# A new order of the attention steps beside the projections of a hybrid encoder layer

## Chip, cores and metric

One core of a Trainium2 chip runs the whole layer in one launch. The metric is the device time of one execution in microseconds (us); lower is better. Both kernels compute the same outputs with the same instructions; they differ in the order in which some of them stand.

## What is computed

One step of a layer for 1024 prompt tokens (16 chunks of 64) and 8 running streams of 16 new tokens over 512 cached positions. Cut to what matters here:

```
z = rmsnorm(x, g_pre) @ w_in                    # q k v, gates ga gb, indexer qi ki wi, conv bg cg hc
iscore = sum_h relu(qi_h . ki) * wi_h           # 16 indexer heads of 64, for each query and key
sel = top_k(iscore with later chunks at -inf)   # k = 256 (prompt), 132 (streams)
attn = softmax(q . k[sel]) @ v[sel]             # 8 query heads, 2 key heads of 128
conv = bg * conv3(cg * hc)
y = x + rmsnorm([attn * silu(ga), conv * silu(gb)] @ w_out, g_post)
```

No row is gathered: the selection becomes an additive mask (0 or -1e30) over all keys, and the softmax runs over all keys up to the query's own block.

## The kernel before

Tokens form two groups. Group A has prompt tokens 0 to 511 and the 128 stream tokens, group B prompt tokens 512 to 1023. The program runs four phases of matrix products on TensorE (PE) one after the other: the projection of A (line 1313), the projection of B (line 1389), the output product of A and that of B (both line 1427). Every fp32 product is made of three fp32r products: weights and activations are split into a high and a low part, and high*high, high*low, low*high are summed. The high part of a weight half (`w_hi`) is written by ScalarE (ACT, line 1602), the low part (`w_lo`) by GpSimd (POOL, line 1263) in these phases, and PE waits for both. Three halves fit in a ring, so a split is at most two halves ahead.

From the second phase on the work is cut in **slots**: a slot is an eighth of a weight tile, two steps of the contraction, six matmuls in the projection of B. Slots 488 to 975 are the projection of B, in the tile order key/indexer keys, k, v, `qi`, `q`, six `ga` gate tiles, then per convolution channel tile `cg`, `hc`, `bg`, `gb`, then the last two `ga`. Slots 976 to 1103 are the output product of A, the rest that of B. The attention is put between the slots as **steps**. Every engine runs its own share of a step at the step's slot, in program order, and waits on semaphores for the others. Blocks are of 128 queries: 0 to 3 lie in A, 4 to 7 in B, and `s` is all streams. The steps are:

- `IK` and `QI` load indexer keys and queries and split them; `HEAD` makes the scores of two indexer heads of a block: products on PE into two PSUM banks (line 1448), relu on ACT (line 1810), weighted sum into `isc` on VectorE (DVE, lines 2312 and 2315). The next-but-one product waits for that sum.
- `TK` is one round of the selection on DVE: `MAX8` finds the eight largest scores of each row (line 2327), `MATCH_REPLACE8` strikes them out (line 2328). A block of the prompt takes 32 rounds, the streams 17. The last round writes the mask (line 2332), which goes through DRAM. `isc` has two buffers, so the scores of a block wait until the selection of the block before last is done.
- `KK`, `VV`, `QQ` load and split the keys and values of one key head and the queries of one block, with the gate and the mask. `S` makes the logits of one query head: product on PE (line 1448), mask and row maximum on DVE (line 2399), Exp on ACT (line 1851), and the division on DVE (lines 2374 and 2376); `NRM` is the division of the fourth head. `PT` transposes the probabilities (PE line 1284, split on ACT and DVE) and multiplies them with the values (PE line 1497). `ZZ` multiplies with the gate and stores.
- `QS`, `IKS`, `HS`, `SEL`, `ISCS` are the streams' scores, `QQS`, `KS`, `SS`, `PS`, `VS`, `VT`, `ZS` their softmax.

Between the steps the convolution of a channel tile runs on DVE: `conv_input` when its `hc` tile is done (lines 2221 to 2223), `conv_taps` when its `bg` tile is done (lines 2199, 2201, 2232). They come every 32 slots, the input at slots 720, 752, 784 and so on, the taps eight slots later. ACT evaluates Silu on each `ga` tile (line 1754, at slots 664 to 704) and each `gb` tile (line 1767, every 32 slots from 736).

Where a step stands is set by the list `LINE` (line 315), the order of all steps but the selection rounds, and by `placement()` (line 351). It walks the slots, keeps a modelled clock for PE, ACT and DVE, and appends the next step of `LINE` to the slot as soon as its operands should be there (`ready`). Selection rounds fill what DVE time its model finds free (`rounds_until`). The loads of a step are issued by SyncE (SP), ten slots ahead, or later where a buffer comes free later. SP's queue holds all transfers in order, the weights' among them.

```
        while turn < len(LINE) and not SLOTS * OUT_A - 5 <= slot <= SLOTS * OUT_A:
            step = LINE[turn]
            if slot < spilled_at(step) + 3 or ready(step) > pe + 0.1 or pe - now > 3.5:
                break
            rounds_until(pe + {"HEAD": 1.2, "PT": 1.3, "S": 0.5, "ZZ": 0.75}.get(step[0], 0) + SLACK, slot)
            run(step)
```

Of the kernel before, what the change touches and what calls it, by code (L numbers as in the profile page):

```python
# [279 lines left out]
def index_steps(b):  # L280
    out = [("QI", b, 0)]
    for hp in range(IH // 2):
        out += [("HEAD", b, hp)]
        if hp == 2:
            out += [("QI", b, 1)]
    return out


def stream_index_steps():
    return [("QS",)] + [step for b in range(NB) for step in (("IKS", b), ("HS", b, 0), ("HS", b, 1), ("SEL", b))] + [("ISCS",)]  # L290


def softmax_steps(group, kv):
    blocks = range(4) if group == "A" else range(4, 8)
    out = [("KK", group, kv), ("QQ", blocks[0], kv), ("VV", group, kv)]
    for b in blocks:
        out += [("S", b, kv, h) for h in range(4)] + [("NRM", b, kv), ("PT", b, kv, 0)]
        if b != blocks[-1]:
            out += [("QQ", b + 1, kv)]
        out += [("PT", b, kv, j) for j in range(1, b + 1)] + [("ZZ", b, kv)]  # L300
    return out


def stream_softmax_steps():
    out = [("QQS",), ("KS", 0)]
    for b in range(NB):
        out += [("SS", b)] + ([("VT", b - 1)] if b else []) + ([("KS", b + 1)] if b + 1 < NB else []) + [("PS", b), ("VS", b)]
    return out + [("VT", NB - 1), ("ZS",)]


def round_steps(b):
    return [("TK", b, r) for r in range(ROUNDS_S if b == "s" else ROUNDS)]


LINE = ([("CHUNKS", 0), ("CHUNKS", 1), ("IK", "A", 2)] + index_steps(2) + index_steps(3) + stream_index_steps()
        + softmax_steps("A", 0) + [("IK", "B", 4)] + index_steps(4) + index_steps(5) + softmax_steps("A", 1)
        + [("IK", "B", 6)] + index_steps(6) + stream_softmax_steps() + index_steps(7) + softmax_steps("B", 0)
        + softmax_steps("B", 1))
SELECTED = [step for b in BLOCKS for step in round_steps(b)]


# [2346 lines left out]
```

## Time and profile before

| | us |
|---|---|
| three runs: median (lowest to highest) | 2130.9 (2130.01 to 2133.47) |
| the profiled execution: its own time | 2130.27 |
| its span, from the first to the last instruction | 2128.1 |
| PE busy | 2103.1 |
| DVE busy | 1563.6 |
| ACT busy | 859.1 |
| POOL busy | 455.8 |

The profile is of one execution, with times counted from the start of its span. Busy time is the union of an engine's instructions. Consecutive matmuls overlap: one takes 398 ns from start to end in the projection of B, but the next starts some 233 ns after it, so a wait of PE shows as a longer step between two starts, and only the part beyond the overlap shows as idle time.

### The profile page before, as it was taken

How to read it: one execution, taken by the hardware profiler on the slowest of the kernel's cores; microseconds unless marked ns; L12 is line 12 of the kernel's file. 1: busy time of each engine (PE TensorE's matmuls, PEld its weight loads, DVE VectorE, ACT ScalarE, POOL GpSimd, SP SyncE). 2: the span in 40 equal slices, each digit the busy share in tenths (PEclk: the TensorE clock that was granted, in tenths of full speed). 3: DMA queues.
4: the chain of work that ended last, by engine and by line, in shares of the span. 5: the costliest groups of instructions: out<-in, count | busy, mean ns of one | idle time of the engine just before them, and what ended most of it. 6: DMA issues, size and time to landing. Idle time of an engine off the chain costs nothing.

```text
span 2128.1 us, 29800 instructions
## 1 busy us (share of the span) xinstructions
PE 2103.1 (99%) x11365; PEld 1846.7 (87%) x11365; DVE 1563.6 (73%) x2348; ACT 859.1 (40%) x1232; POOL 455.8 (21%) x201
## 2 busy tenths in 40 slices
PE   9899999999999999999999999999999999999998
PEld 9899999999999998888887877787888888888886
DVE  8887778888888897989598888899985554152105
ACT  8453333333333454333455533442324543232222
POOL 0000000000000013333333333233342322443341
PEclk9999999999999999999999999999999999999999
DMA  7353322222322446544344555432322631467344
GB/s 270 127 177 123 115 105 86 88 94 89 112 87 86 161 158 146 157 141 142 110 136 136 126 165 160 137 106 101 101 91 95 207 128 66 144 205 274 123 168 168
DMA packets 169836, 287.76 MB, mean 135 GB/s; under 512 B 43616, under 2 KB 97888, under 8 KB 169568
## 3 DMA queue, kind: packets, MB, share of 16 engines
q1 hardware_dynamic: 169696, 285.86, 41.2%
q8 instruction: 91, 1.49, 0.3%
q14 instruction: 49, 0.40, 0.1%
HBM read 244.25 MB, written 41.56 MB: 134 GB/s over the span
## 4 chain that ended last, share of the span: by engine, by line
PE 87%; DVE 8%; ACT 2%; DMA 1%; issue 1%; SPq 0%; DVEq 0%; ACTq 0%
PE ps L1313 32%; PE ps L1389 27%; PE ps L1427 18%; PE ps L1448 5%; PE ps L1497 2%; PE ps L1284 2%; DVE isc L2328 1%; DVE top L2327 1%; DVE w_lo L1988 1%; PE ps L1565 1%; DVE act_parts L1988 1%; DVE xop L1988 1%; ACT w_hi L1602 0%; DVE isc L2315 0%; DMA msk<-z_mask 0%
## 5 line engine op out<-in xcount | busy, mean ns | idle before, releaser
L1263 POOL TENSOR_TENSOR w_lo<-w_raw,w_hi 128x1024 fp32r<-128x1024 f32 x186 | 453.2, 2437 | 1629.7 <-ACT w_hi L1602 1629.6
L1313 PE MATMUL ps<-xop,w_hi 128*128 128x320 f32 x3440 | 761.4, 310 | 6.5 <-DVE xop L1988 3.5
L1389 PE MATMUL ps<-act_parts,w_hi 128*128 128x512 f32 x1952 | 619.0, 398 | 0.0
L1602 ACT ACTIVATE w_hi<-w_raw 128x1024 fp32r<-128x1024 f32 x345 | 365.2, 1059 | 618.7 <-PE ps L1427 206.0
L1313 PEld LDWEIGHTS ps<-xop,w_hi 128*128 128x128 f32 x3440 | 578.2, 189 | 7.9 <-issue 6.9
L1313 PE MATMUL ps<-xop,w_lo 128*128 128x320 f32 x1720 | 532.9, 310 | 0.0
L1389 PEld LDWEIGHTS ps<-act_parts,w_hi 128*128 128x128 f32 x1952 | 361.4, 188 | 81.6 <-issue 1.8
L1389 PE MATMUL ps<-act_parts,w_lo 128*128 128x512 f32 x976 | 385.1, 395 | 0.0
L1427 PE MATMUL ps<-w_hi,act_parts 128*128 128x512 f32 x1024 | 334.1, 397 | 0.0
L1313 PEld LDWEIGHTS ps<-xop,w_lo 128*128 128x128 f32 x1720 | 324.9, 189 | 0.0
L1988 DVE TENSOR_TENSOR w_lo<-w_raw,w_hi 128x1024 fp32r<-128x1024 f32 x159 | 193.8, 1220 | 57.0 <-ACT w_hi L1602 54.9
L1427 PEld LDWEIGHTS ps<-w_hi,act_parts 128*128 128x128 f32 x1024 | 192.8, 188 | 46.5
L1389 PEld LDWEIGHTS ps<-act_parts,w_lo 128*128 128x128 f32 x976 | 183.3, 188 | 44.1
L1427 PE MATMUL ps<-w_lo,act_parts 128*128 128x512 f32 x512 | 202.8, 396 | 0.0
L2327 DVE MAX8 top<-isc 128x8 f32<-128x384 f32 (+6 forms) x209 | 183.0, 875 | 5.7 <-DVE nat L2265 0.2
L2328 DVE MATCH_REPLACE8 isc<-top,isc 128x384 f32<-128x384 f32 (+6 forms) x209 | 180.0, 861 | 0.0
L2151 DVE TENSOR_TENSOR ev<-ev,ps 128x320 f32<-128x320 f32 x232 | 104.5, 483 | 70.0 <-PE ps L1313 54.4
L1427 PEld LDWEIGHTS ps<-w_lo,act_parts 128*128 128x128 f32 x512 | 96.4, 188 | 22.9
L2315 DVE SCALAR_TENSOR_TENSOR isc<-ps,wi_nat,isc 128x384 f32<-128x384 f32 (+5 forms) x90 | 85.6, 951 | 29.5 <-ACT ps L1810 21.6
L1810 ACT ACTIVATE ps<-ps 128x384 f32<-128x384 f32 (+5 forms) x96 | 67.3, 740 | 90.4 <-PE ps L1448 90.4
L1602 ACT ACTIVATE w_hi<-w_sum 128x1024 fp32r<-128x1024 f32 x58 | 61.3, 1057 | 100.0 <-PE ps L1313 98.4
L1988 DVE TENSOR_TENSOR pt_lo<-ps,pt_hi 128x512 fp32r<-128x512 f32 x72 | 49.8, 691 | 69.0 <-ACT pt_hi L1602 67.5
(213 smaller groups left out, 1989.3 us busy)
## 6 DMA issues: line engine op xcount, KB each, us to landing
w_raw<-in_w_in SPq DMA_DIRECT2D x244, 512.0 KB, 4.8
w_raw<-in_w_out SPq DMA_DIRECT2D x72, 512.0 KB, 4.7
conv<-in_x_prompt SPq DMA_DIRECT2D x17, 512.0 KB, 6.7
conv<-z_mix SPq DMA_DIRECT2D x28, 256.0 KB, 3.6
qraw<-z_qi SPq DMA_DIRECT2D x24, 256.0 KB, 4.5
x<-in_x_a SPq DMA_DIRECT2D x8, 640.0 KB, 10.9
fin_x<-in_x_prompt SPq DMA_DIRECT2D x10, 512.0 KB, 8.0
qraw<-z_q SPq DMA_DIRECT2D x16, 256.0 KB, 3.0
```

The source lines that it names most:

```text
L1263: nc.gpsimd.tensor_tensor(w_lo[:, r], weight_source(h), w_hi[:, r].bitcast(F32), ALU.subtract).then_inc(sem_w_lo, 1)
L1313: last = nc.tensor.matmul(ps[:, bank, 0:HALF_A], wt[:, o % RING, k], xop[:, u, part, k], start=(start and k == 0 and wt is w_hi and part = ...
L1389: last = nc.tensor.matmul(ps[:, bank, 0:T_B], wt[:, r, k % 8], a[:, k], start=(k == 0 and wt is w_hi and a is act_hi), stop=(k == KT - 1 a ...
L1427: last = nc.tensor.matmul(out_place(pair, i), a, out_weights(wt, h)[:, k], start=(kk == 0 and part == 0), stop=(kk == KT - 1 and part == 2))
L1448: last = nc.tensor.matmul(ps[:, bank + x, 0:c], lhs, rhs[:, c * x:c * (x + 1)], start=(i == 0), stop=(i == len(operands) - 1))
L1602: return nc.scalar.activation(out, in_, ACT.Copy)
L1810: nc.scalar.activation(v, v, ACT.Relu, scale=(ID * IH * 1.0) ** -0.5).then_inc(sem_relu, 1)
L1988: return nc.vector.tensor_tensor(out, x, hi.bitcast(F32), ALU.subtract)
L2151: nc.vector.tensor_tensor(out, out, ps[:, BANK[p, i], 0:HALF_A], op).then_inc(sem_cmb, 1)
L2315: ins = nc.vector.scalar_tensor_tensor(out=like(isc), in0=v, scalar=wi, in1=like(isc), op0=ALU.mult, op1=ALU.add)
L2327: link(nc.vector.max(top8[:], isc[:, 0:w]))
L2328: link(nc.vector.match_replace(isc[:, 0:w], top8[:], isc[:, 0:w], NEG_TAKEN))
```

## The change

Only the list `LINE` differs. Before, the softmax of the first key head of group A came after the streams' scores, and that of the second key head after the scores of block 5. Now the scores of blocks 4 and 5 come first, then the softmax of the first key head, and the softmax of the second key head comes after the scores of block 7. All steps, their instructions and their buffers are the same.

```diff
 LINE = ([("CHUNKS", 0), ("CHUNKS", 1), ("IK", "A", 2)] + index_steps(2) + index_steps(3) + stream_index_steps()
-        + softmax_steps("A", 0) + [("IK", "B", 4)] + index_steps(4) + index_steps(5) + softmax_steps("A", 1)
-        + [("IK", "B", 6)] + index_steps(6) + stream_softmax_steps() + index_steps(7) + softmax_steps("B", 0)
-        + softmax_steps("B", 1))
+        + [("IK", "B", 4)] + index_steps(4) + index_steps(5) + softmax_steps("A", 0)
+        + [("IK", "B", 6)] + index_steps(6) + stream_softmax_steps() + index_steps(7) + softmax_steps("A", 1)
+        + softmax_steps("B", 0) + softmax_steps("B", 1))
```

The planner turns this into slots (first to last of each piece; `softmax A0` is the first key head of group A, and so on):

| piece | before | now |
|---|---|---|
| streams' scores | 527 to 577 | the same |
| softmax A0 | 577 to 626 | 639 to 687 |
| scores of 4, of 5 | 629 to 643, 646 to 663 | 604 to 619, 622 to 639 |
| softmax A1 | 663 to 711 | 789 to 837 |
| scores of 6 | 715 to 731 | 691 to 705 |
| streams' softmax | 731 to 794 | 705 to 771 |
| scores of 7 | 796 to 812 | 773 to 789 |
| softmax B0, up to block 6's logits | 812 to 876 | 837 to 876 |
| selection of 6, of 7 | 776 to 859, 861 to 933 | 747 to 842, 852 to 930 |
| softmax B0, the rest | to 964 | to 963 |
| softmax B1 | 984 to 1041 | the same |

Three places show how instructions move. The first is ACT in the softmax of block 1, second key head of group A. `F,stat<-F,stat 128x256` is Exp on one query head (`x4`: all four), `ev<-ps` with a table load ahead of it is Silu on a `ga` tile, `pt_hi` belongs to the transpose. Before:

```order
L1851 ACT_TABLE_LOAD
L1851 ACTIVATE F,stat<-F,stat 128x256 x3
L1754 ACT_TABLE_LOAD
L1754 ACTIVATE ev<-ps 128x512
L1602 ACTIVATE w_hi<-w_raw 128x1024
L1851 ACT_TABLE_LOAD
L1851 ACTIVATE F,stat<-F,stat 128x256
L1602 ACTIVATE pt_hi<-ps 128x512
```

Now:

```order
L1851 ACT_TABLE_LOAD
L1851 ACTIVATE F,stat<-F,stat 128x256 x4
L1602 ACTIVATE conv<-ps 128x512
L1602 ACTIVATE w_hi<-w_raw 128x1024
L1602 ACTIVATE pt_hi<-ps 128x512
```

The Silu, its table load and the load back to Exp are no longer between the third and the fourth head. Over the whole program ACT has 30 table loads before and 24 now.

The second place is DVE at the end of the scores of block 6 (`isc` rows of 896) before, with the convolution (`conv`) among them:

```order
L1988 TENSOR_TENSOR qv<-qraw,qv 64x1024
L2221 COPY conv<-u_prev 128x2
L2222 TENSOR_TENSOR conv<-ps,conv 128x512
L2223 COPY cs_p<-conv 128x2
L2315 SCALAR_TENSOR_TENSOR isc<-ps,wi_nat,isc 128x896 x2
L2327 MAX top<-isc 128x8
L2328 MATCH_REPLACE isc<-top,isc 128x768
L2315 SCALAR_TENSOR_TENSOR isc<-ps,wi_nat,isc 128x896 x2
```

Now the scores of block 6 have no convolution among them, and those of block 7 (rows of 1024) meet a `conv_input`, but no taps:

```order
L2315 SCALAR_TENSOR_TENSOR isc<-ps,wi_nat,isc 128x1024 x2
L2221 COPY conv<-u_prev 128x2
L2222 TENSOR_TENSOR conv<-ps,conv 128x512
L2223 COPY cs_p<-conv 128x2
L2315 SCALAR_TENSOR_TENSOR isc<-ps,wi_nat,isc 128x1024 x2
L2327 MAX top<-isc 128x8
L2328 MATCH_REPLACE isc<-top,isc 128x896
```

So block 7 now has the place that block 6 had.

The third place is SP's queue ahead of the scores of block 4: `z_qi<-ev` stores the last `qi` tile of group B, `qraw<-z_qi` loads the block's indexer queries from it. Before, 13 rows of other work stood between the two. Now:

```order
L939 DMA z_qi<-ev 128x512 [waits ev_rdy0]
L885 DMA w_raw<-in_w_in 128x1024 [waits w_lo]
L985 DMA qraw<-z_qi 64x8x128 [waits qq_lo,qi_lo,ss_pe,ev_out1,ev_out0]
L985 DMA qraw<-z_qi 64x8x128
L885 DMA w_raw<-in_w_in 128x1024 [waits w_lo]
```

The load follows the store directly, and waits for it (`ev_out0`).

## Rows read from the trace of the kernel before

**Rows 1.** The page: span, TensorE's busy time and granted clock (tenths, 40 slices)
```profile
span 2128.1 us, 29800 instructions
...
PE 2103.1 (99%) x11365; PEld 1846.7 (87%) x11365; DVE 1563.6 (73%) x2348; ACT 859.1 (40%) x1232; POOL 455.8 (21%) x201
...
PEclk9999999999999999999999999999999999999999
```

**Rows 2.** Busy times by stretch: window, length, PE, PEld, DVE, ACT, POOL, clock, DMA
```profile
938.50:1645.00 706.50, 703.85 (x3352) 568.37 (x3351) 595.03 (x980) 301.62 (x428) 236.35 (x97) 1.00 0.40 124
```

**Rows 3.** Chain of waits, a stretch of the projection of B: start, length, what
```profile
1513.17 82.60 PE ps L1389 x354
```

**Rows 4.** Waits of PE over the span: us in total, times, longest
```profile
PE ps L1347 <- DVE gbc L2112: 3.8, 1, 3.8
```

**Rows 5.** PE in time order at four waits: start, length, instruction, idle before
```profile
1133.02 0.40 PE L1389 MATMUL ps<-act_parts,w_lo 128*128 128x512 f32 x1
1134.65 0.66 PE L1284 MATMUL ps<-ident,F 128*128 128x128 f32 x4 [1.24 <-DVE F L2376]
...
1214.47 0.37 PE L1448 MATMUL ps<-keys_lo,qv 128*128 128x448 f32 x1
1214.95 0.47 PE L1448 MATMUL ps<-keys_hi,qv 128*128 128x448 f32 x1
...
1228.72 0.40 PE L1389 MATMUL ps<-act_parts,w_lo 128*128 128x512 f32 x1
1229.62 0.44 PE L1448 MATMUL ps<-keys_hi,qv 128*128 128x448 f32 x1 [0.50 <-DVE isc L2315]
...
1486.20 0.50 PE L1497 MATMUL ps<-pt_lo,qv 128*128 128x512 f32 x1 [0.38 <-DVE pt_lo L1988]
```

**Rows 6.** ACT in time order ahead of the first of these waits
```profile
1128.87 1.28 ACT L1754 ACT_TABLE_LOAD   x1
1130.17 0.60 ACT L1754 ACTIVATE ev<-ps 128x512 f32<-128x512 f32 x1
1130.94 1.06 ACT L1602 ACTIVATE w_hi<-w_raw 128x1024 fp32r<-128x1024 f32 x1 [0.17 <-ACT ev L1754]
1132.02 1.28 ACT L1851 ACT_TABLE_LOAD   x1
1133.31 0.51 ACT L1851 ACTIVATE F<-F,stat 128x256 f32<-128x256 f32 x1
```

**Rows 7.** DVE in time order within the scores of block 6
```profile
1209.23 2.25 DVE L2221 COPY conv<-u_prev 128x2 f32<-128x2 f32 x1
...
1212.11 0.17 DVE L2223 COPY cs_p<-conv 128x2 f32<-128x2 f32 x1
...
1223.54 2.27 DVE L2199 TENSOR_SCALAR conv<-conv,wcv 128x512 f32<-128x512 f32 x1
```

**Rows 8.** ACT's groups, 938.5 to 1645: busy us, mean ns, idle us before, releaser
```profile
L1602 ACT ACTIVATE w_hi<-w_raw 128x1024 fp32r<-128x1024 f32 x97 | 102.6, 1058 | 117.6 <-PE ps L1389 111.6 <-ACT ev L1754 2.9 <-ACT conv L1602 1.7
```

**Rows 9.** DMA issues of the span: transfer, count, KB each, median us to landing
```profile
qraw<-z_qi SPq DMA_DIRECT2D x24, 256.0 KB, 4.5
...
z_qi<-ev SPq DMA_DIRECT2D x8, 256.0 KB, 3.1
```

**Rows 10.** Groups of ACT and DVE, 785 to 1660: the splits of indexer queries
```profile
L1602 ACT ACTIVATE qv<-qraw 128x1024 fp32r<-128x1024 f32 x12 | 12.7, 1056 | 4.1 <-PE ps L1497 4.1
...
L1988 DVE TENSOR_TENSOR qv<-qraw,qv 64x1024 fp32r<-64x1024 f32 x12 | 14.8, 1235 | 0.4
```

**Rows 11.** Chain of waits and PE in time order ahead of softmax B1
```profile
1666.66 8.53 DMA z_ga<-ev
...
1681.82 0.41 PE L1448 MATMUL ps<-keys_hi,q_hi 128*128 128x320 f32 x1 [0.88 <-DVE q_lo L1988]
```

**Rows 12.** Busy times by stretch near the start; columns as in rows 2
```profile
70.00:73.00 3.00, 0.12 (x1) 0.00 (x0) 2.38 (x10) 1.83 (x3) 0.00 (x0) 1.00 0.16 15
...
73.00:80.00 7.00, 6.08 (x25) 6.08 (x26) 6.72 (x14) 2.42 (x3) 0.00 (x0) 0.51 0.18 68
```

## Prediction

> **What bounds the kernel now.** The page comes first: TensorE is busy for 2103.1 us of a span of 2128.1, in every part of it at full granted clock by the tenths shown, while ACT and DVE have room [rows 1]. So the end is set by the number of matmuls and by the moments in which PE waits, and the change adds and removes no matmul. The next view is the busy time by stretch, over the part that the change touches: from slot 577, where the first key head of group A starts, to slot 963, where both orders meet again. It begins at 938.5 us and ends at 1645.0. PE is busy for 703.85 of its 706.50 us [rows 2]. All idle time that a new order could win there is 2.65 us, plus what the overlap of consecutive matmuls hides at each wait. The chain of waits says the same from the other side: where no step stands between the slots, 354 matmuls take 82.60 us, 1.40 us for the six of a slot, on PE alone [rows 3].
>
> What is left is to see where those 2.65 us lie. PE in time order shows the waits [rows 5]. A step between two starts is some 0.23 us in the projection and some 0.20 in a product with 448 columns; what goes beyond is lost.
>
> - At 1133.02 the step is 1.63 us, a loss of 1.40: a transpose waits for probabilities of block 1, second key head of group A.
> - At 1214.47 it is 0.48, a loss of 0.28, and at 1228.72 it is 0.90, a loss of 0.67. Both are scores of block 6, waiting for DVE.
> - At 1486.20 PE was idle for 0.38 us, waiting for the low part of a transposed tile in the softmax of the first key head of group B.
>
> **The change part by part.** The softmax of the first key head moves 62 slots back, the second 126, the scores of blocks 4 to 7 and the streams' softmax come 23 to 26 slots earlier. Products, reductions, selection rounds and loads are the same in number and shape; POOL's queue does not change. That work costs nothing more, as long as each engine has it done when PE comes to it. The sum is therefore one of waits that go and waits that come.
>
> *Softmax A1 leaves the gate tiles.* Ahead of the wait of 1.40 us, ACT had done three of four Exps, then loaded a table (1.28), evaluated Silu (0.60), split a weight half (1.06), loaded the table for Exp again (1.28), and only then ran the fourth Exp at 1133.31 [rows 6]. Now the Silu of that block stands elsewhere, the four Exps are together, and the transposes come at the same distance. The first key head does come among gate tiles, but its blocks 0 and 1 are done before the Silus load tables, and no Silu splits the four Exps of its blocks 2 and 3. A plain copy and a weight split between Exps cost 0.60 and 1.06, which is 2.56 less than with the two loads, more than the 1.40 of the wait. I take all of it: **minus 1.40**. The bounds are 0 and 1.40.
>
> *Scores of block 6 leave the convolution.* Its first DVE instruction took 2.25 us for two columns where a like copy took 0.17, the first one of the taps 2.27 [rows 7]. Now these scores end at slot 705, ahead of the first input at 720. **Minus 0.95** (0.28 and 0.67); bounds 0 and 0.95.
>
> *Scores of block 7 meet an input.* Nearest is the same place in block 6, a loss of 0.28 [rows 5]; the taps, which cost 0.67 there, come at slot 792, after the last head at 789. **Plus 0.28**, between 0 and 0.67.
>
> *Scores of block 4 meet the streams' selection* (to slot 614) on DVE, which they had to themselves before. Block 5 ran beside the selection of block 4 without a wait of its own in the rows, so I take the smallest loss seen in scores, **plus 0.28**, between 0 and 0.67.
>
> *The second key head and block 4 of group B now meet the taps* of slots 792, 824 and 856, where before blocks 4 and 5 did. I leave the 0.38 us as it is: nothing, between minus 0.38 and plus 0.67.
>
> *SP's queue.* The loads of the moved steps keep their distances, except in one place: the queries of block 4 are now loaded right behind the store of the tile that they come from, and SP waits in between, with weight loads queued behind. That tile is evacuated at slot 592, the first scores stand behind slot 604: 13 slots of 1.40, or 18.2 us. In that time come the evacuation (0.60, as the Silu in rows 6, the same shape), the store (3.1), the load (4.5) and the two splits (1.06 and 1.24), 10.5 us together with nothing for issue [rows 9, 10]. Some 7.7 us are spare, which also cover the weights behind the wait, since four halves are loaded ahead. No cost, unless the transfers are late (a rival below).
>
> *The end.* What the title of the change speaks of, the second key head as filler while the last selection runs, moves nothing behind it. The last selection ends three slots earlier, the logits of block 7 wait for it as before, and from slot 984 on every step has its old slot. Nothing that waits in rows 11 changes.
>
> Sum: -1.40 - 0.95 + 0.28 + 0.28 = -1.79 us. The profiled execution took 2130.27, 0.63 below the median of the runs shown, so 2128.5 for its like and **2129.1** against the median: 0.08% less. A measurement of this kernel can tell about 0.2%, or 4.3 us, from no change.
>
> **A rule against the rows.** Each table load took 1.28 us, and the Silu behind it began 0.02 us after its end [rows 6]. ACT waited 111.6 us for PE ahead of the weight splits of the stretch [rows 8], so loads saved are waiting time gained: nothing in the sum but the one wait above. The Trainium skill, ScalarE: Activation LUTs, section "What ACT_TABLE_LOAD costs", gives 1283 ns for the load, which the trace agrees with, and some 1380 ns of drain beside it, which the trace does not show here. An estimate by that page would be 2.66 us for each switch, 16 us for the six that go, if ACT set the pace.
>
> **The rivals.**
>
> 1. *The waits only move.* Every stretch of attention has its conflict with the convolution, and what block 6 loses another step takes up: the second key head at slots 792 and 824, block 7 at 784. For it: the long first instruction of the convolution comes every 32 slots wherever the steps stand. Against it: the largest wait, 1.40, came from Silu and not from there. Then -1.79 becomes something between -0.4 and +1, and the time 2130.5 to 2132.
> 2. *Slower: the queries of block 4 come late.* A store like this one, of a gate tile ahead of softmax B1, took 8.53 us to land when the queues were full, and PE then waited 0.88 us [rows 11]. If both transfers took so long, the chain above would be 20.0 us against 18.2. It decides at 7.7 us more than the medians. With a little more on top PE would stand as long as it did in its longest wait, 3.8 us [rows 4], and there the granted clock fell: 1.00 from 70 to 73 us, 0.51 from 73 to 80 with PE back at work [rows 12], which is the lower of its two levels, 1.2 GHz, and cost about half of those 7 us, 3.4. That makes 7.2 us: 2129.1 + 7.2 = 2136. Against it: nothing but weights and small stores is in the queues at slots 592 to 600, and the medians leave 7.7 us.
> 3. *Faster: ACT sets the pace after all.* Six loads of 1.28 us fewer would be 7.7 us: 2123. Against it are the 111.6 us that ACT waited for PE, and the 2.65 us of idle time, which no order can undercut.
> 4. *The change does not do what its words say*, keep work for the last selection. As worked out, that is so and costs nothing; it is part of the forecast.
>
> **How the numbers follow.** The forecast has a chance of 0.58, waits that only move 0.29, late queries (or another wait over 4 us) 0.08, faster by more than 0.2% 0.05. The first two are within 0.2%: **same 0.87, faster 0.05, slower 0.08**. The range takes in both. Its low end is 2126.7: all 2.65 us of idle time gone from 2130.9, with what the overlap hides at four waits (0.16 each, 1.40 less 1.24 at the first), and the 0.9 us that the lowest run lies below the median. Its high end is 2133.0: the second case at 2132 and one more wait of the size of rows 11.
>
> **What would show it.** In the profile after: PE busy unchanged within 1 us; the step of 1.63 us gone, transposes of both key heads of group A waiting for nothing; scores of block 6 without a wait, block 7 with one of some 0.3 us at the input of slot 784; 24 table loads; the output product as before. The forecast is wrong if PE's busy time changes by more than 2 us, if a single wait in the stretch exceeds 3 us, or if the granted clock falls there.

## The result: slower by 0.14%, and the profile after

| | before | after |
|---|---|---|
| median (22 runs each), us | 2129.98 | 2133.31 |
| lowest to highest | 2128.78 to 2133.47 | 2131.82 to 2135.88 |
| profiled execution: own time, span | 2130.27, 2128.1 | 2132.45, 2130.3 |

The ratio is 1.0014, interval 1.0008 to 1.0019: 3.3 us slower by the medians, where 0.08% faster was forecast. The time lies 0.3 us above the range. The two profiled executions differ by 2.2 us, so the profiles hold two thirds of what the medians show. The page of the new kernel, against [rows 1]:

```profile
span 2130.3 us, 29793 instructions
...
PE 2103.7 (99%) x11365; PEld 1846.2 (87%) x11365; DVE 1574.0 (74%) x2348; ACT 851.8 (40%) x1226; POOL 458.0 (21%) x201
...
PEclk9999999999999999999999999999999999999999
```

PE has the same work and the same clock. DVE is 10.4 us busier with the same 2348 instructions: some of them take longer now, and that is the first trace to follow. The second is in the waits of PE (us in total, times, longest; `issue` means that the profile shows no releaser), here those of the softmax from group A on:

```profile
PE ps L1497 <- DVE pt_lo L1988: 2.4, 3, 1.5
PE ps L1448 <- issue: 1.6, 2, 0.9
...
PE ps L1497 <- ACT pt_hi L1602: 0.7, 1, 0.7
...
PE ps L1448 <- DVE q_lo L1988: 0.3, 1, 0.3
```

From 938.5 to 1335 us PE has no idle time left, so the waits of [rows 5] at 1133.02 and 1228.72 are gone. Nearly all that came instead lies behind 1390 us. PE in time order at its three main places (start, length, instruction, idle before):

```profile
1394.65 0.39 PE L1389 MATMUL ps<-act_parts,w_lo 128*128 128x512 f32 x1
1395.73 0.47 PE L1448 MATMUL ps<-keys_hi,q_hi 128*128 128x512 f32 x1 [0.69 <-issue]
...
1461.50 0.39 PE L1389 MATMUL ps<-act_parts,w_lo 128*128 128x512 f32 x1
1462.77 0.41 PE L1448 MATMUL ps<-keys_hi,q_hi 128*128 128x384 f32 x1 [0.88 <-issue]
...
1481.26 0.50 PE L1497 MATMUL ps<-pt_lo,qv 128*128 128x512 f32 x1 [1.51 <-DVE pt_lo L1988]
...
1484.52 0.49 PE L1497 MATMUL ps<-pt_lo,qv 128*128 128x512 f32 x1 [0.46 <-DVE pt_lo L1988]
...
1487.70 0.50 PE L1497 MATMUL ps<-pt_lo,qv 128*128 128x512 f32 x1 [0.39 <-DVE pt_lo L1988]
```

Behind the step at 1394.65 (slot 824) come the first logits of block 3, second key head of A; behind the one at 1461.50 (slot 859) the first of block 5, first key head of B; the other three are the transposed tiles of block 5's probabilities (slots 867 to 869). In the same way I compared every step between two starts of matmuls with the median step of its kind, and added up by slots what lies above it. This is a working of mine from all starts, in us; small tiles always show some, and the projection of A is left out. The first and the last row hold the same steps in both kernels and differ by 0.5 and 0.6, which is about what the working can tell:

| slots | before | after | what stands there now |
|---|---|---|---|
| up to 577 | 4.4 | 4.9 | streams' scores |
| 577 to 705 | 4.4 | 2.3 | scores of 4 to 6, softmax A0 |
| 705 to 790 | 15.2 | 15.5 | streams' softmax, scores of 7 |
| 790 to 843 | 3.7 | 3.4 | softmax A1, start of B0 |
| 843 to 876 | 1.7 | 5.4 | B0, blocks 4 and 5; selection of 7 |
| 877 to 976 | 1.8 | 3.1 | B0, blocks 6 and 7 |
| output products | 3.3 | 2.7 | B1 |

The scores of block 6, which stood at slots 715 to 731 before, have changed rows, so the second and third row belong together: 1.8 us were gained in slots 577 to 790, where gains were forecast. In slots 843 to 976, the softmax of the first key head of group B, 5.0 were lost, most of it within 34 slots.

What happens there is seen on DVE and POOL, in time order, around PE's wait of 1.51. DVE, after:

```profile
1476.31 1.21 DVE L2328 MATCH_REPLACE8 isc<-top,isc 128x1024 f32<-128x1024 f32 x1
1477.55 2.81 DVE L2242 TENSOR_TENSOR ev<-conv 128x512 f32<-128x512 f32 x1
1480.51 0.69 DVE L1988 TENSOR_TENSOR pt_lo<-ps,pt_hi 128x512 fp32r<-128x512 f32 x1
1481.12 2.75 DVE L1988 TENSOR_TENSOR q_lo<-qraw,q_hi 128x512 fp32r<-128x512 f32 x1
1483.79 0.68 DVE L1988 TENSOR_TENSOR pt_lo<-ps,pt_hi 128x512 fp32r<-128x512 f32 x1
```

POOL, after:

```profile
1477.43 2.38 POOL L1263 TENSOR_TENSOR w_lo<-w_raw,w_hi 128x1024 fp32r<-128x1024 f32 x1 [5.77 <-ACT w_hi L1602]
1480.93 2.38 POOL L1263 TENSOR_TENSOR w_lo<-w_raw,w_hi 128x1024 fp32r<-128x1024 f32 x1 [1.12 <-ACT w_hi L1602]
```

The same work in the kernel before, DVE:

```profile
1477.99 0.88 DVE L2242 TENSOR_TENSOR ev<-conv 128x512 f32<-128x512 f32 x1
...
1481.66 0.69 DVE L1988 TENSOR_TENSOR q_lo<-qraw,q_hi 128x512 fp32r<-128x512 f32 x1
```

And POOL, before:

```profile
1475.91 2.41 POOL L1263 TENSOR_TENSOR w_lo<-w_raw,w_hi 128x1024 fp32r<-128x1024 f32 x1 [3.91 <-ACT w_hi L1602]
1483.07 2.39 POOL L1263 TENSOR_TENSOR w_lo<-w_raw,w_hi 128x1024 fp32r<-128x1024 f32 x1 [4.75 <-ACT w_hi L1602]
```

`ev<-conv` is the product of the convolution with its gate, `q_lo<-qraw,q_hi` the split of the next block's queries. Both read two operands in SBUF, the on-chip memory. A weight split of POOL began 0.12 us ahead of the first and 0.19 ahead of the second, and each ended 0.55 us after that split did (1480.36 against 1479.81, 1483.87 against 1483.31). In the kernel before, the gate product began 0.33 us ahead of the end of a split and took 0.88, and the query split fell between two of them and took 0.69. `pt_lo`, which reads one operand from PSUM, takes 0.68 to 0.69 in all its 72 places. So the reading is: POOL's split holds these DVE instructions until it ends, the `pt_lo` behind them is late, and PE waits for it. The two splits begin 7.16 us apart before and 3.50 after. ACT writes `w_hi` ahead of each, and came to the first of them only behind an Exp, a table load and a Silu (1474.23 to 1476.12); that this brings the splits together is read from the order and not tested.

DVE is not fuller than it was. Its busy time in the 53.6 us around the place (length, then PE, PEld, DVE, ACT, POOL, clock, DMA), before and after:

```profile
1444.30:1497.90 53.60, 53.21 (x240) 42.47 (x238) 50.67 (x65) 14.75 (x18) 19.90 (x9) 1.00 0.25 83
1444.30:1497.90 53.60, 50.36 (x240) 40.63 (x240) 49.84 (x68) 19.70 (x30) 14.39 (x6) 1.00 0.19 64
```

It had 50.67 us of work there before and has 49.84 now, in both full of selection rounds. Before, PE waited for a `pt_lo` once, for 0.38 us. What differs is that two instructions take 2.81 and 2.75 us in place of 0.88 and 0.69.

The two waits that the profile puts down to nothing (`issue`) come from DVE as well. The first logits of a block wait for `zat`, the last step (`ZZ`, line 2416) of the block before, and at both places PE began 0.31 us after it ended. DVE ahead of the two, after:

```profile
1386.10 2.89 DVE L1988 TENSOR_TENSOR q_lo<-qraw,q_hi 128x512 fp32r<-128x512 f32 x1
...
1394.73 0.69 DVE L2416 TENSOR_TENSOR zat<-ps,sga 128x512 f32<-128x512 f32 x1
...
1456.92 2.33 DVE L2199 TENSOR_SCALAR conv<-conv,wcv 128x512 f32<-128x512 f32 x1
...
1461.77 0.69 DVE L2416 TENSOR_TENSOR zat<-ps,sga 128x512 f32<-128x512 f32 x1 [0.21 <-DVE conv L2232]
```

And POOL:

```profile
1386.04 2.40 POOL L1263 TENSOR_TENSOR w_lo<-w_raw,w_hi 128x1024 fp32r<-128x1024 f32 x1 [3.05 <-ACT w_hi L1602]
...
1456.56 2.41 POOL L1263 TENSOR_TENSOR w_lo<-w_raw,w_hi 128x1024 fp32r<-128x1024 f32 x1 [6.60 <-ACT w_hi L1602]
```

The first `zat` stands behind a held query split and two rounds, the second, that of block 4, behind all the taps of slot 856, the first of which is held.

The Trainium skill has this as a rule, SBUF — State Buffer, section "Who interferes with whom": a DVE instruction with two SBUF inputs contends with a GpSimd instruction that reads SBUF, and whichever is issued first has the pair of SBUF ports that the two engines share for its whole length. The trace agrees, with 2.81 us against 0.88.

### The profile page after: what moved, and what is told of

The parts are those of the page before. It is cut to its first block, busy times and chain, and to the rows that moved or that the text cites. A ratio compares the mean times of both kernels' runs of the same rounds, so it can differ in the third digit from the quotient of the medians.

```text
span 2130.3 us, 29793 instructions
## 1 busy us (share of the span) xinstructions
PE 2103.7 (99%) x11365; PEld 1846.2 (87%) x11365; DVE 1574.0 (74%) x2348; ACT 851.8 (40%) x1226; POOL 458.0 (21%) x201
## 4 chain that ended last, share of the span: by engine, by line
PE 84%; DVE 10%; ACT 2%; SPq 2%; DMA 1%; issue 1%; DVEq 0%; ACTq 0%
PE ps L1313 31%; PE ps L1389 24%; PE ps L1427 18%; PE ps L1448 5%; PE ps L1497 2%; DVE isc L2328 2%; DVE top L2327 2%; PE ps L1284 2%; DVE w_lo L1988 1%; SPq L993 1%; PE ps L1565 1%; DVE act_parts L1988 1%; DVE xop L1988 1%; DVE ev L2242 0%; ACT w_hi L1602 0%
## 6 DMA issues: line engine op xcount, KB each, us to landing
x<-in_x_a SPq DMA_DIRECT2D x8, 640.0 KB, 10.4
```

## Experiments

The theories: **H**, holds by POOL, where DVE is full, make the loss; **F**, DVE is full there by itself, since the selection of block 7 now starts at slot 852 and not at 861; **O**, one half of the new order is bad in itself. In the recorded expectations H is theory 1 (port), F theory 2 (rounds), and theory 3 is the case of O that blames the second key head. The ratio is to the kernel before, run beside it on the same chip; the change itself was run with the result alone, and a difference to it is one of medians from two series of runs. The kernel before had medians of 2129.95 to 2130.35 us in all four series.

| kernel | median us (runs) | ratio, interval | DVE, POOL busy us |
|---|---|---|---|
| the change, for comparison | 2133.31 (22) | 1.0014, 1.0008 to 1.0019 | 1574.0, 458.0 |
| first part of the change alone | 2129.66 (11) | 0.9996, 0.9987 to 1.0004 | 1560.3, 458.7 |
| second part alone | 2130.22 (11) | 0.9999, 0.9991 to 1.0008 | 1572.2, 458.5 |
| change, POOL's splits cut in two | 2124.43 (8) | 0.9971, 0.9961 to 0.9982 | 1537.2, 498.0 |
| change, last selection held back | 2127.36 (11) | 0.9984, 0.9976 to 0.9993 | 1563.3, 458.2 |
| before, splits cut in two | 2127.15 (11) | 0.9985, 0.9977 to 0.9994 | 1545.2, 498.3 |
| change, splits cut in four | 2124.15 (6) | 0.9969, 0.9958 to 0.9981 | 1516.3, 569.5 |
| change, cut in two and held back | 2123.83 (6) | 0.9968, 0.9956 to 0.9980 | 1530.8, 498.0 |
| first part, cut in two | 2126.18 (11) | 0.9980, 0.9971 to 0.9988 | 1535.2, 497.8 |
| change, ten splits cut in two | 2129.40 (11) | 0.9998, 0.9990 to 1.0007 | 1570.8, 461.0 |
| change, cut in four and held back | 2124.09 (9) | 0.9973, 0.9963 to 0.9983 | 1512.3, 565.9 |

**Each half of the order by itself.** The first part: scores of 4 and 5 ahead of any softmax, but both key heads of A directly behind them. Against the kernel before:

```diff
-        + softmax_steps("A", 0) + [("IK", "B", 4)] + index_steps(4) + index_steps(5) + softmax_steps("A", 1)
+        + [("IK", "B", 4)] + index_steps(4) + index_steps(5) + softmax_steps("A", 0) + softmax_steps("A", 1)
```

> The first part of the change alone: scores of blocks 4 and 5 ahead of any softmax, but the second key head of group A directly behind the first. Theory 1 (port): VectorE instructions that read two SBUF operands, or copy in SBUF, are held until GpSimd's running weight split ends; where such holds fall behind the second key head of group A and at the softmax of blocks 4 and 5 of group B, TensorE waits. Softmax B0 lies at slots 846 to 875 here as in the change (843 to 872), so waits of 2 to 4 us stay there and the time is 2132 to 2134. Theory 2 (rounds): the rounds of the last selection among the transposes make the low parts late; they begin at slot 843, so the same place costs as much. Theory 3 (second key head): its place at slots 789 to 837 beside the taps costs the time; here it lies at 693 to 734 beside the gate tiles, and the time is that of before, 2130.

The second part: the first key head ahead of the scores of 4 as before, the second key head behind those of 7. Against the change, as are the edits that follow unless said otherwise:

```diff
-        + [("IK", "B", 4)] + index_steps(4) + index_steps(5) + softmax_steps("A", 0)
+        + softmax_steps("A", 0) + [("IK", "B", 4)] + index_steps(4) + index_steps(5)
```

> The second part alone: the first key head where it was before, the second behind the scores of block 7 (slots 802 to 843), softmax B0 at 851 to 881. Theories 1 and 2: waits at the softmax of blocks 4 and 5 as large as in the change, but at other slots, 2132 to 2134. Theory 3: as slow as the change, 2133, with the waits in the second key head. If the early scores of blocks 4 and 5 are what costs: 2130.

Neither differs from the kernel before (2130.34 here), so every expectation that foresaw a loss missed: those of theories 1 and 2 in both runs, and that of theory 3 in the second. The second part has the second key head within seven slots of where the change has it (802 to 844 against 796 to 837), so keeping it for the last selection is not what costs, and O falls. The slots as such don't make the loss either. In the first part the logits of block 5 begin at slot 863, four behind the change, and the last selection begins at 843, but the gate product and the query split each begin while no split runs, and are not held:

```profile
1480.89 0.69 DVE L2242 TENSOR_TENSOR ev<-conv 128x512 f32<-128x512 f32 x1
...
1484.91 0.68 DVE L1988 TENSOR_TENSOR q_lo<-qraw,q_hi 128x512 fp32r<-128x512 f32 x1
```

So the new order loses where its two halves together let these instructions meet POOL's splits. It is a matter of fractions of a microsecond: the gate product above began 0.26 us before a split did (1481.15).

**The holds shortened everywhere.** POOL's split of a weight half as two instructions on half of it each, with the signal after the last.

```diff
-                nc.gpsimd.tensor_tensor(w_lo[:, r], weight_source(h), w_hi[:, r].bitcast(F32), ALU.subtract
-                                        ).then_inc(sem_w_lo, 1)
+                for c in range(2):
+                    k = slice(4 * c, 4 * (c + 1))
+                    last = nc.gpsimd.tensor_tensor(w_lo[:, r, k], weight_source(h)[:, k], w_hi[:, r, k].bitcast(F32),
+                                                   ALU.subtract)
+                last.then_inc(sem_w_lo, 1)
```

> The change, with each of GpSimd's weight splits cut into two instructions of half the size. Theory 1 (port): a hold lasts at most about 1.2 us in place of 2.4; the gate product and the query split in block 5 of group B fall from 2.8 us to 1.8 or less, the wait of 1.7 us to under 0.8, and the time falls by 1.5 to 3 us against the change, to 2130.5 to 2132. Theory 2 (rounds): the waits stay within 0.3 us of what they were, 2133.

The change becomes 8.9 us faster, and faster than before, where 1.5 to 3 was expected. POOL's group of splits in this kernel (count | busy us, mean ns | idle before), whose lines are numbered three higher:

```profile
L1265 POOL TENSOR_TENSOR w_lo<-w_raw,w_hi 128x512 fp32r<-128x512 f32 x372 | 495.4, 1353 | 1581.9 <-ACT w_hi L1605 1581.9
```

It costs POOL 40 us more, of which it has plenty, and frees 36.8 us of DVE. The same place on DVE:

```profile
1473.10 1.72 DVE L2245 TENSOR_TENSOR ev<-conv 128x512 f32<-128x512 f32 x1
1474.96 0.69 DVE L1991 TENSOR_TENSOR pt_lo<-ps,pt_hi 128x512 fp32r<-128x512 f32 x1
1475.57 0.94 DVE L1991 TENSOR_TENSOR q_lo<-qraw,q_hi 128x512 fp32r<-128x512 f32 x1
...
1478.54 1.21 DVE L2331 MATCH_REPLACE8 isc<-top,isc 128x1024 f32<-128x1024 f32 x1
```

And POOL beside it, two splits to a row:

```profile
1472.97 3.00 POOL L1265 TENSOR_TENSOR w_lo<-w_raw,w_hi 128x512 fp32r<-128x512 f32 x2 [4.20 <-ACT w_hi L1605]
1477.60 2.55 POOL L1265 TENSOR_TENSOR w_lo<-w_raw,w_hi 128x512 fp32r<-128x512 f32 x2 [1.62 <-ACT w_hi L1605]
```

The gate product now waits for one piece, and the next DVE instruction gets in between. A round of the selection (1478.54) is not held at all: it takes 1.21 us beside a split as it did without one. In the stretch one wait of PE is left, of 0.7 us, the one at slot 859; the one at slot 824 is gone, with the query split ahead of it at 0.68. The loss above usual steps in slots 843 to 876 falls from 5.4 to 2.1; the rest of the gain is spread over other stretches. That speaks for H, but a cut of all splits helps everywhere, so this run alone does not say what the change lost.

**The full DVE removed.** The planner puts no round of block 7's selection before slot 873, where block 5 is done.

```diff
-            if opened not in done or dve + round_time(step) > time:
+            if opened not in done or dve + round_time(step) > time or (step[1] == 7 and slot < 873):
```

> The change, with no round of the last selection before slot 873, so that none stands beside blocks 4 and 5 of group B; it then ends 16 slots later and the softmax of block 7, first key head, 19 slots later, up to slot 981. Theory 2 (rounds): the waits at slots 860 to 870, 3.9 us together, shrink below 1 us and the time falls by 2 to 3.5 us if the later end costs nothing. Theory 1 (port): the gate product and the query split still fall on two weight splits in a row, and the wait of 1.7 us shrinks by less than half.

DVE in time order there:

```profile
1473.13 0.68 DVE L1988 TENSOR_TENSOR q_lo<-qraw,q_hi 128x512 fp32r<-128x512 f32 x1
1476.67 0.69 DVE L1988 TENSOR_TENSOR pt_lo<-ps,pt_hi 128x512 fp32r<-128x512 f32 x1 [2.86 <-ACT pt_hi L1602]
1477.28 1.90 DVE L2242 TENSOR_TENSOR ev<-conv 128x512 f32<-128x512 f32 x1
1479.32 0.69 DVE L1988 TENSOR_TENSOR pt_lo<-ps,pt_hi 128x512 fp32r<-128x512 f32 x1
```

The gate product is still held for a microsecond, but DVE has idle time between the transposes now, the `pt_lo` behind the gate product is in time, and PE does not wait: the only wait left in the stretch is that of 0.7 us at slot 824, and the loss in slots 843 to 876 is 1.1. The selection of block 7 ends 16 slots later (946) and the second key head of B begins two slots later, which costs nothing that shows. Theory 2 had the direction and theory 1 missed, but the time fell by 6.0 us, where 2 to 3.5 was expected: the loss in slots 877 to 976 went down as well, by some 1.8. The run does not separate H from F, since it moves the query split as well, which now begins beside no split and takes 0.68. What it does show is a held gate product (1.90) that costs PE nothing where DVE has room. With the rows above, where a full DVE cost PE 0.38 us in the kernel before, it suggests that the loss needs both: instructions held by POOL, and a DVE without room to catch up.

**The ten splits of that place.** Only the splits issued at slots 840 to 879 are cut in two.

```diff
-                nc.gpsimd.tensor_tensor(w_lo[:, r], weight_source(h), w_hi[:, r].bitcast(F32), ALU.subtract
...
+                cuts = 2 if 840 <= 4 * (h - OPS_A) + 8 * NP - 8 < 880 else 1
+                for c in range(cuts):
+                    k = slice(8 // cuts * c, 8 // cuts * (c + 1))
```

> The change, with only the ten weight splits issued at slots 840 to 879 cut in two, of the 122 in the projection of B. If the loss of the change is made there by holds upon a full VectorE, these ten win most of what is lost at slots 843 to 876 (5.39 us beyond the usual steps in the change, 2.05 with all splits cut) and leave the rest: 3 to 4 us off the change, 2129.5 to 2130.5. If cutting helps everywhere alike, ten of 122 give 0.7 us: 2132.5.

Ten of 186 splits take the ratio from 1.0014 to 0.9998, 0.16% or 3.4 us, which by the two intervals I estimate as 1 to 6 us. The loss in slots 843 to 876 falls from 5.4 to 2.0, which is 3.4 as well. The gate product and the query split are held for less, with their lines numbered four higher:

```profile
1476.19 1.72 DVE L2246 TENSOR_TENSOR ev<-conv 128x512 f32<-128x512 f32 x1
...
1478.66 0.94 DVE L1992 TENSOR_TENSOR q_lo<-qraw,q_hi 128x512 fp32r<-128x512 f32 x1
```

None of PE's waits in the stretch is for a `pt_lo` any more:

```profile
PE ps L1452 <- issue: 1.4, 2, 0.7
PE ps L1501 <- ACT pt_hi L1606: 0.5, 1, 0.5
```

This run ties the result to its cause: the added loss of slots 843 to 876 is in these holds. F by itself falls, since DVE has the same rounds in the same place. It does not bring back the gain forecast. The wait at slot 824 stays, whose split is not among the ten, and so does the loss in slots 877 to 976 (3.0 us against 1.8 before). At slot 859 0.68 us of the 0.88 stay too: there the two pieces hold two taps in turn, for 1.22 and 1.67 us, where the whole split held one for 2.33 and the next took 0.75.

**What the order is worth without the holds.** The cut in two, in the kernel before and in the first part alone.

```diff
-                nc.gpsimd.tensor_tensor(w_lo[:, r], weight_source(h), w_hi[:, r].bitcast(F32), ALU.subtract
...
+                for c in range(2):
+                    k = slice(4 * c, 4 * (c + 1))
...
```

In the kernel before:

> The kernel before, with each of GpSimd's weight splits in two instructions. If the holds make TensorE wait in every order, the order of before gains too, by the part of its waits that lie behind holds (block 6 beside the convolution 1.2 us, softmax B0 1.3 us, the first slots of the projection of B 1 us): 2126 to 2128, still 2 us or more above the change with the same split (2124.4), because the wait of 1.4 us from the gate tiles' table loads stays. If the new order only suffered from holds, and the old one does not, it stays at 2130.

In the first part alone:

> The first part of the change alone, with the weight splits in two. Its waits beyond those at every order are some 4 us, half of them behind holds: 2124 to 2126. If the order of the second key head matters without holds, it differs from the change with the same split (2124.4) by over 1.5 us.

The kernel before gains 3.2 us from it, the first part 3.5, the change 8.9. The first part comes 0.2 us above what was expected of it. With short holds the change is thus 2.7 us faster than the old order (2124.43 against 2127.15), for which I estimate 0 to 6 us from the two intervals: the sign is likely, the size is rough. The first part is 1.0 faster than the old order, which the intervals can't tell from nothing.

**Combined.** Four pieces in place of two; two pieces with the selection held back; four pieces with it.

```diff
-                nc.gpsimd.tensor_tensor(w_lo[:, r], weight_source(h), w_hi[:, r].bitcast(F32), ALU.subtract
...
+                for c in range(4):
+                    k = slice(2 * c, 2 * (c + 1))
...
```

> The change, with the weight splits in four instructions. Port: a hold lasts at most some 0.7 us; the waits left at slots 860 to 870 come from the rounds and the taps themselves, about 1 us, and the time is 2123 to 2124.5. If cutting the splits helps by something other than the length of a hold (a later start, fewer holds), four pieces are no better than two, or worse by their overhead.

```diff
+            if opened not in done or dve + round_time(step) > time or (step[1] == 7 and slot < 873):
...
+                for c in range(2):
+                    k = slice(4 * c, 4 * (c + 1))
...
```

> The change, with the weight splits in two and no round of the last selection before slot 873. Each alone took 8.9 and 6.0 us off the change, and both act on the same waits at slots 843 to 876. If a wait needs a full VectorE and a hold together, the two do not add up: 2122 to 2124. If they were independent causes they would add: 2118.5.

```diff
+            if opened not in done or dve + round_time(step) > time or (step[1] == 7 and slot < 873):
...
+                cuts = 4
+                for c in range(cuts):
+                    k = slice(8 // cuts * c, 8 // cuts * (c + 1))
...
```

> The change with weight splits in four pieces and no round of the last selection before slot 873: the best of each. The two act on the same waits, so little is left to win over either with cut splits (2123.8 and 2124.2): 2123 to 2124.

All three lie with the cut in two, 2123.8 to 2124.4 us, and can't be told apart. With four pieces no wait of PE is left from 938.5 to 1690 us, the one at slot 859 included. They free another 21 us of DVE, and the time shows nothing of it, and the held selection, worth some 6 us by itself, is worth nothing once the splits are short. Two separate causes would have added up to 2118.5; this fits one cause with two conditions. Two pieces are the version to keep: 0.29% faster than the kernel before, with the interval from 0.18 to 0.39%.

## Why the prediction was wrong

- *What bounds the kernel* was right: PE's busy time changed by 0.6 us, the clock not at all, and the difference is waits of PE.
- *Softmax A1 leaves the gate tiles* and *scores of block 6 leave the convolution*: right. No idle time of PE is left between 938.5 and 1335 us. *Scores of block 7 meet an input* and *scores of block 4 meet the streams' selection*: 0.28 each was forecast, and neither has a wait. The four terms stand in slots 577 to 790 and sum to -1.79; the table has -1.8 there. That they agree so well is luck: two terms were 0.28 too dear, and the prediction had not counted a fourth late step, of 0.28 at 1230.29 in the scores of block 6, which went too.
- *SP's queue* and the rival of the late queries: no wait of PE for block 4's queries shows, and the clock did not fall.
- *The second key head and block 4 of group B now meet the taps ... nothing, between minus 0.38 and plus 0.67*: this step failed. Measured, slots 843 to 876 lost 3.7 us more, slots 877 to 976 another 1.3. The step took the 0.38 us wait of [rows 5] as the price of that place, one wait of one DVE instruction, and its bounds from single waits elsewhere. Of what it named, the second key head lost 0.85 at slot 824 (1.08 from start to start at 1394.65, 0.23 usual), and block 4, whose `zat` stands behind the taps, 1.04 at slot 859. It did not look at block 5, to which the same slots belong, and where the three transposes waited 1.51, 0.46 and 0.39.
- *POOL's queue does not change. That work costs nothing more, as long as each engine has it done when PE comes to it*: the premise behind that step, and what was wrong in its mechanism. The list of instructions is the same, but the time of one is not: it depends on what POOL does beside it, and the new order moved DVE's work against POOL's splits. A sum of DVE's work in the window would not have shown it, since that is no larger than before (49.84 us against 50.67). The long rows were there to be read: the copy of two columns and the first tap, 2.25 and 2.27 us in [rows 7], were put down to the convolution, as if they were long in themselves. A like copy at 0.17 in the same rows says they are not. Neither reads two whole operands in SBUF, so these rows show holds beyond the instructions that do. The query split ahead of the copy and POOL in time order, in the kernel before:

```profile
1207.98 1.22 DVE L1988 TENSOR_TENSOR qv<-qraw,qv 64x1024 fp32r<-64x1024 f32 x1
```

```profile
1208.26 3.20 POOL L1263 TENSOR_TENSOR w_lo<-w_raw,w_hi 128x1024 fp32r<-128x1024 f32 x1 [7.42 <-ACT w_hi L1602]
...
1223.13 2.40 POOL L1263 TENSOR_TENSOR w_lo<-w_raw,w_hi 128x1024 fp32r<-128x1024 f32 x1 [6.91 <-ACT w_hi L1602]
```

  The copy ended at 1211.48, the first split at 1211.46; the tap at 1225.81, the second split at 1225.53. In the groups of the stretch the split of a block's softmax queries (`q_lo`) took 968 ns in the mean before (12 of them), 1331 after, and 775 with the splits cut.
- *The rivals*: that the waits only move was the nearest, at 2130.5 to 2132, with the right kind of place and too small a price. What it said for itself, that the convolution's first instruction is long wherever the steps stand, was the same misreading. The one on the slower side was another mechanism and did not come.
- *The range*: its upper end held room for one more wait of 0.88. Six came in the stretch, the two longest of 0.88 and 1.51. Five were behind held instructions, at slots 824 and 859 and at the three transposes: none of the five is left with four pieces. The sixth, of 0.66 us at 1596.70, is put down to ACT.

The sum with the measured terms: 1.8 gained in slots 577 to 790, 0.3 in 790 to 843, 5.0 lost in 843 to 976, and in the first and last row 0.1 gained net, makes +2.8. Less 0.5 in the projection of A, which the change does not touch, that is 2.3, and the profiled spans differ by 2.2.

What stays open: what makes the 1.3 us more in slots 877 to 976, which stay with the ten splits cut and go with the selection held back or with all splits cut, and what the 1.8 us are that the cut in two gains ahead of slot 577.

## What to carry to other kernels

Where one engine is busy for 99%, a new order is priced at the places that it fills, not only at those that it empties: ask of each product there which of the supporting engine's instructions stand ahead of it, and what runs beside them, before a conflict is called free. The engine's busy time alone does not tell; here it was no larger at the place of the loss. Where an instruction takes several times its usual time in some rows, look which engine was at work beside it. Here it was GpSimd, and cutting its long instruction in two, at a price in GpSimd time that nobody waits for, gained 3.2 us in the old order and 8.9 in the new. The planner of this kernel models PE, ACT and DVE each by itself and cannot see such a hold, so an order that lost is worth another trial once the holds are short.

## What the runs showed of the hardware

That POOL's instruction holds DVE to its end was not expected in the prediction, nor how much of DVE's busy time such holds were: pieces of half the size took 36.8 us off it, quarters 57.7, of 1574.0. A selection round beside a split was not held (1.21 us), nor any `pt_lo` (0.69). The hold goes the other way too: the split at 1208.26 took 3.20 us and not 2.40, beside a DVE query split that had started 0.28 earlier and ended 0.94 after it began. Cutting isn't free for POOL: a piece takes 1.353 us in the mean, where half of a whole split of 2.449 would be 1.225. ACT's six table loads fewer lowered its busy time by 7.3 us, and PE gained by them the one wait at 1133.02, as forecast.
